# Cross attention with its values projected last and its heads run between the values' units, and an earlier step for the second mixer's head weights

### What does this kernel compute?

```python
def memory_cross_attention(h, mem_n, w_q, w_kv, w_o):      # h, mem_n: 256 x 2048
    q = (h @ w_q).reshape(B, S, 4, 128)
    kv = (mem_n @ w_kv).reshape(B, -1, 2, 4, 128)          # keys: first 512 columns, values: last 512
    k, v = kv[:, :, 0], kv[:, :, 1]
    s = jnp.einsum('bshd,bmhd->bhsm', q, k).astype(jnp.float32) * HEAD_DIM ** -0.5
    p = jax.nn.softmax(s, axis=-1).astype(v.dtype)
    o = jnp.einsum('bhsm,bmhd->bshd', p, v).reshape(B, S, MEM_WIDTH)
    return o @ w_o
...
        # second block: 8 heads, each a gated sum of a compressed, a selected and a window attention
        o_attn = nsa_attention(q, k_cmp, heads(zvc, G), k_sel, heads(zvs, G), k_win, heads(zvw, G), gates, ...)
        o_rec = rglru_block(zx, zy, ...)
        o = jnp.concatenate([rmsnorm(o_attn, attn_out_g[i]), rmsnorm(o_rec, rec_out_g[i])], axis=-1)
        h = h + rmsnorm(o @ w_out[i], mix_post_g[i])
```

### What was edited?

The key and value projection is taken apart: the keys' column block stays first, the queries follow, and the values' block comes last. The value units use the memory's activations as the stationary operand and the weights as the moving one, so that the values come out as tokens by features, and the transposes of them go; the norm's factor, now one per partition, is turned by two transposes into a column and applied when the values are evacuated. Scores, maximum, exponentials, weights and turns of the four heads run between the eight value units; the heads' value products follow the last unit. Buffers for the weights of all four heads replace two pairs. In the second mixer VectorE computes a head's weights at step s + 2 instead of s + 3. In the output projection the attention's statistic moves from the second to the fourth unit, TensorE no longer waits behind it for the variance, the first evacuation moves from the fourth step to the seventh, and the recurrence's sums are folded before the first unit of wo_r.

```diff
-PHASES = [..., ("w_ckv", 2, 8), ("w_cq", 1, 8), ("w_co", 4, 2),
+PHASES = [..., ("w_ck", 1, 8), ("w_cq", 1, 8), ("w_cv", 1, 8), ("w_co", 4, 2),
+M_SCORES = [1, 2, 3, 4]
...
# TensorE
-            def stat(name, src, bank=7):
+            def stat(name, src, bank=7, wait=True):
...
-                pe.wait_ge(var_ready, N[name] + 1)
+                if wait:
+                    pe.wait_ge(var_ready, N[name] + 1)
...
-            pe.wait_ge(proj_out, 8)
-            for n in range(2):
-                for j in range(4):
-                    h, kt = (4 * n + j) // 2, j % 2
-                    mm = pe.transpose(acc[:, 6 + n, j * P:(j + 1) * P],
-                                      HFc[:, MKV + 4 + h, kt * P:(kt + 1) * P], ident[:, :])
-                mm.then_inc(m_vtp, 1)
...
+            def v_unit(n, u):
+                s = n % SLOTS
+                pe.wait_ge(lo_done, n + 1)
+                for k in range(2):
+                    x = OPR[:, 2 * u + k, :, :]
+                    w_hi, w_lo = wh[:, s, k * NB:(k + 1) * NB], wl[:, s, k * NB:(k + 1) * NB]
+                    for t in range(2):
+                        hi, lo = x[:, 0, t * P:(t + 1) * P], x[:, 1, t * P:(t + 1) * P]
+                        pe.matmul(acc[:, 4 + t, :], hi, w_hi, start=u == 0 and k == 0, stop=False)
+                        pe.matmul(acc[:, 4 + t, :], hi, w_lo, start=False, stop=False)
+                        mm = pe.matmul(acc[:, 4 + t, :], lo, w_hi, start=False, stop=u == 7 and k == 1)
+                mm.then_inc(units_used, 1)
...
-            m_scores(0)
+            for u in range(8):
+                v_unit(PH["w_cv"]["u0"] + u, u)
+                if u == 0:
+                    pe.wait_ge(rstd_ready, N["mem"] + 1)
+                    for t in range(2):
+                        mm = pe.transpose(acc[:, 6, t * P:(t + 1) * P], RSTDM[:, t * P:(t + 1) * P], ident[:, :])
+                    mm.then_inc(m_ctp, 1)
+                if u - 3 in M_SCORES:
+                    m_turn(M_SCORES.index(u - 3))
+                if u in M_SCORES:
+                    m_scores(M_SCORES.index(u))
...
             for h in range(4):
-                if h + 1 < 4:
-                    m_scores(h + 1)
-                m_turn(h)
                 m_values(h)
-            pe.wait_ge(xs_lo, XS["catt"] + 4)
...
-                if n == 1:
-                    stat("attn", colsum)
+                if n == 3:
+                    stat("attn", colsum, wait=False)
...
                 if n == 1:
-                    stat("rec", colsum)
+                    pe.wait_ge(var_ready, N["attn"] + 1)
+                    stat("rec", colsum, wait=False)
# ScalarE
+            for u in range(8):
+                split(PH["w_cv"]["u0"] + u + LEAD, 0)
+                if u in M_SCORES:
+                    m_exp(M_SCORES.index(u))
+                if u - 3 in M_SCORES:
+                    h = M_SCORES.index(u - 3)
+                    act.wait_ge(m_tp, h + 1)
+                    act.activation(PTm[h], acc[:, 2 + h % 2, :], ACT.Copy).then_inc(m_pt, 1)
...
+            act.activation(HF[:, MV + 512:MV + 1024], acc[:, 5, :], ACT.Copy, scale=SM[:, 59:60]).then_inc(m_vnat, 1)
# VectorE
+            for u in range(8):
...
+                if u - 2 in M_SCORES:
+                    m_normalize(M_SCORES.index(u - 2))
+                if u in M_SCORES:
+                    m_max(M_SCORES.index(u))
+                split(PH["w_cv"]["u0"] + u + LEAD, 0)
...
+            dve.tensor_scalar(HF[:, MV:MV + 512], acc[:, 4, :], SM[:, 58:59], None, ALU.mult).then_inc(acc_free, 1)
...
             for s in range(84):
                 if s in STAGE_END:
                     evac_stage(STAGE_END[s], s)
-                if s - 3 in NSTART:
-                    n_weights(NSTART.index(s - 3))
+                if s - 2 in NSTART:
+                    n_weights(NSTART.index(s - 2))
                 if s in NSTART:
                     n_max(NSTART.index(s))
...
             ph = PH["wo_a"]
             for n in range(16):
-                if n % 4 == 3:
-                    c = n // 4
-                    dve.wait_ge(units_used, ph["u0"] + n + 1)
+                if n in (6, 7, 11, 15):
+                    c = (6, 7, 11, 15).index(n)
+                    dve.wait_ge(units_used, ph["u0"] + 4 * c + 4)
...
-                if n == 0:
+                if n == 1:
                     dve.wait_ge(n_of, 8)
                     fold("attn", HFc[:, OF + 4:OF + 8, :])
-                if n == 1:
+                if n == 4:
                     rstd("attn")
...
+            fold("rec", HFc[:, OF + 12:OF + 16, :])
             ph = PH["wo_r"]
             for n in range(16):
...
-                if n == 0:
-                    fold("rec", HFc[:, OF + 12:OF + 16, :])
                 if n == 1:
                     rstd("rec", RSTDM)
```

More of the change, by code:

```diff
@@ L58 @@
 NVEC = _n
-PHASES = [("w_in", 5, 8), ("w_in_b", 7, 8), ("w_out", 4, 8), ("w_ckv", 2, 8), ("w_cq", 1, 8), ("w_co", 4, 2),
+PHASES = [("w_in", 5, 8), ("w_in_b", 7, 8), ("w_out", 4, 8), ("w_ck", 1, 8), ("w_cq", 1, 8), ("w_cv", 1, 8), ("w_co", 4, 2),
           ("up", 22, 8), ("down", 4, 22), ("ff1_up", 22, 8), ("ff1_down", 4, 22),
@@ L264, in program @@
                                                        sem("d_inv"), sem("d_std"), sem("d_mix"))
-        m_vtp, m_vnat = sem("m_vtp"), sem("m_vnat")
+        m_ctp, m_col, m_vnat = sem("m_ctp"), sem("m_col"), sem("m_vnat")
         m_s, m_mx, m_p, m_pn, m_tp, m_pt, m_o = (sem("m_s"), sem("m_mx"), sem("m_p"), sem("m_pn"),
@@ L295, in t1_count @@
         def t1_count(g):
-            return g + 1 - (0 if g < 5 else 11 if g < 76 else 28)
+            return g + 1 - (0 if g < 5 else 11 if g < 18 else 12 if g < 76 else 29)
         def stat_bank(ph):
@@ L454, in _ @@
                      a["w_out"][256 * r:256 * r + 256, NB * c:NB * c + NB].rearrange("(k p) n -> p k n", p=P))
-            stream("w_ckv", *plain(a["w_ckv"]))
+            stream("w_ck", *plain(a["w_ckv"]))
             stream("w_cq", *plain(a["w_cq"]))
+            stream("w_cv", *plain(a["w_ckv"], NB))
             stream("w_co", *plain(a["w_co"]))
@@ L659, in _ @@
                     stat("mem", colsum)
-            gemm("w_ckv", lambda k: OPR[:, k, :, :], lambda u: pe.wait_ge(xs_lo, XS["mem"] + 16))
+            gemm("w_ck", lambda k: OPR[:, k, :, :], lambda u: pe.wait_ge(xs_lo, XS["mem"] + 16))
             gemm("w_cq", lambda k: HR[:, k, :, :], lambda u: pe.wait_ge(xs_lo, XS["cross"] + 2 * (u + 1)), cross=True)
-            pe.wait_ge(proj_out, 8)
-            for n in range(2):
-                for j in range(4):
-                    h, kt = (4 * n + j) // 2, j % 2
-                    mm = pe.transpose(acc[:, 6 + n, j * P:(j + 1) * P],
-                                      HFc[:, MKV + 4 + h, kt * P:(kt + 1) * P], ident[:, :])
-                mm.then_inc(m_vtp, 1)
-            mv = HF[:, MV:MV + 1024].rearrange("p (h t d) -> p h t d", h=4, t=2)
-            Pm = [S[:, 0:512], S[:, 512:1024]]
-            PTm = [S[:, 1024:1536], S[:, 1536:2048]]
+            mv = HF[:, MV:MV + 1024].rearrange("p (t h d) -> p h t d", t=2, h=4)
+            Pm = [S[:, 512 * h:512 * (h + 1)] for h in range(4)]
+            PTm = [HF[:, 8192 + 512 * h:8192 + 512 * (h + 1)] for h in range(4)]
+            def v_unit(n, u):
[10 more added lines that the diff above has]
+                mm.then_inc(units_used, 1)
             def m_scores(h):
+                if h == 0:
+                    pe.wait_ge(proj_out, 7)
                 if h >= 2:
@@ L689, in m_turn @@
                         mm = pe.transpose(acc[:, 2 + h % 2, kt * T + t * P:kt * T + (t + 1) * P],
-                                          Pm[h % 2][:, t * T + kt * P:t * T + (kt + 1) * P], ident[:, :])
+                                          Pm[h][:, t * T + kt * P:t * T + (kt + 1) * P], ident[:, :])
                 mm.then_inc(m_tp, 1)
@@ L697, in m_values @@
                 for kt in range(2):
-                    mm = pe.matmul(acc[:, 4 + h % 2, 0:T], mv[:, h, kt, :], PTm[h % 2][:, kt * T:(kt + 1) * T],
+                    mm = pe.matmul(acc[:, 6 + h % 2, 0:T], mv[:, h, kt, :], PTm[h][:, kt * T:(kt + 1) * T],
                                    start=(kt == 0), stop=(kt == 1))
                 mm.then_inc(m_o, 1)
-            pe.wait_ge(m_vnat, 2)
-            m_scores(0)
+            pe.wait_ge(acc_free, PH["w_cq"]["c0"])
+            for u in range(8):
[9 more added lines that the diff above has]
+                    m_scores(M_SCORES.index(u))
+            pe.wait_ge(acc_free, PH["w_co"]["c0"])
+            pe.wait_ge(m_vnat, 1)
+            pe.wait_ge(m_col, 1)
             for h in range(4):
-                if h + 1 < 4:
-                    m_scores(h + 1)
-                m_turn(h)
                 m_values(h)
-            pe.wait_ge(xs_lo, XS["catt"] + 4)
             gemm("w_co", *from_op(XS["catt"]))
@@ L833, in rope @@
                         pe.wait_ge(mask_loaded, 32)
```

(60 more changed lines are left out.)

### Where does the old version spend its time?

The page is one execution under the profiler, slowest core; times in us unless marked ns, Lnnn a source line. Parts: engine busy times, 40 slices in busy tenths (PEclk is TensorE's granted clock), DMA queues, the critical chain, the costliest instruction groups (busy, mean ns, idle before and its releaser), DMA issues.

```text
span 3480.0 us, 51874 instructions
## 1 busy us (share of the span) xinstructions
PE 3276.7 (94%) x19838; PEld 2905.3 (83%) x19838; DVE 2117.0 (61%) x2268; ACT 1576.1 (45%) x1873; POOL 89.3 (3%) x38
## 2 busy tenths in 40 slices
PE   8999988999999998999999989987879999999976
PEld 7989976888888886888888878977878888888865
DVE  5666665666665547555555458544785555555466
ACT  5445444554554434444444335435544444443343
POOL 0000200000000100000000000000010000000001
PEclk9999998999999999999999999988999999999988
DMA  7545553666666664666666655733446666655533
GB/s 248 176 146 164 163 164 98 192 187 187 187 187 191 189 187 133 193 193 187 188 188 190 189 169 158 206 92 91 133 133 187 191 188 187 187 189 190 188 124 103
DMA packets 321856, 595.63 MB, mean 171 GB/s; under 512 B 18276, under 2 KB 41988, under 8 KB 321732
## 3 DMA queue, kind: packets, MB, share of 16 engines
q1 hardware_dynamic: 313856, 587.27, 55.0%
q10 hardware_dynamic: 7876, 6.63, 0.6%
HBM read 591.70 MB, written 2.13 MB: 171 GB/s over the span
## 4 chain that ended last, share of the span: by engine, by line
PE 89%; DVE 6%; ACT 3%; issue 1%; DMA 0%; POOL 0%; ACTq 0%; POOLq 0%; DVEq 0%
PE acc L538 25%; PE acc L540 24%; PE acc L543 23%; PE acc L576 4%; PE acc L578 4%; PE acc L579 4%; DVE wl L1389 1%; ACT wh L966 1%; DVE T L1508 1%; DVE X L1513 0%; ACT OPR L1017 0%; DVE SM L1879 0%; ACT HF L1234 0%; ACT S L1234 0%; DVE RSTD L1467 0%
## 5 line engine op out<-in xcount | busy, mean ns | idle before, releaser
L1389 DVE TENSOR_TENSOR wl<-raw,wh 128x1024 fp32r<-128x1024 f32 x1112 | 1385.4, 1254 | 1146.9 <-ACT wh L966 1145.4
L966 ACT ACTIVATE wh<-raw 128x1024 fp32r<-128x1024 f32 x1112 | 1165.6, 1057 | 1388.7 <-PE acc L543 1090.2
L540 PEld LDWEIGHTS acc<-OPR,wl 128*128 128x128 f32 x5056 | 960.0, 190 | 211.4
L538 PE MATMUL acc<-OPR,wh 128*128 128x512 f32 x2692 | 1065.0, 401 | 47.4 <-DVE OPR L1491 40.4
L540 PE MATMUL acc<-OPR,wl 128*128 128x256 f32 x5056 | 1030.3, 280 | 0.0
L543 PE MATMUL acc<-OPR,wh 128*128 128x512 f32 x2364 | 939.5, 397 | 0.0
L538 PEld LDWEIGHTS acc<-OPR,wh 128*128 128x128 f32 x2692 | 517.9, 192 | 72.2 <-issue 37.5
L540 PEld LDWEIGHTS acc<-HR,wl 128*128 128x128 f32 x2208 | 414.8, 188 | 94.9
L538 PE MATMUL acc<-HR,wh 128*128 128x512 f32 x1138 | 447.0, 396 | 3.4 <-DVE T L1403 2.3
L543 PEld LDWEIGHTS acc<-OPR,wh 128*128 128x128 f32 x2364 | 445.8, 189 | 0.0
L540 PE MATMUL acc<-HR,wl 128*128 128x256 f32 x2208 | 439.7, 278 | 0.0
(11 more groups left out here) (304 smaller groups left out, 1903.3 us busy)
## 6 DMA issues: line engine op xcount, KB each, us to landing
raw<-in_w_up SPq DMA_DIRECT2D x176, 512.0 KB, 4.4
raw<-in_ff_w_gate SPq DMA_DIRECT2D x176, 512.0 KB, 3.7
raw<-in_ff_w_up SPq DMA_DIRECT2D x176, 512.0 KB, 4.3
raw<-in_ff_w_down SPq DMA_DIRECT2D x176, 512.0 KB, 3.7
raw<-in_w_in SPq DMA_DIRECT2D x170, 512.0 KB, 4.0
raw<-in_w_down SPq DMA_DIRECT2D x88, 512.0 KB, 3.7
raw<-in_w_out SPq DMA_DIRECT2D x64, 512.0 KB, 3.7
raw<-in_w_ple_gate SPq DMA_DIRECT2D x32, 512.0 KB, 3.7
```

The source lines that it names most:

```text
L538: pe.matmul(acc[:, b + t, :], wh[:, s, col:col + P], x, start=first, stop=False)
L540: mm = pe.matmul(acc[:, b + t, 0:T], wl[:, s, col:col + P], x[:, 0, :], start=False, stop=last and t % 2 == 0)
L966: act.activation(wh[:, s, :], raw[:, s, :], ACT.Copy).then_inc(hi_done, 1)
L1389: dve.tensor_tensor(wl[:, s, :], raw[:, s, :], wh[:, s, :].bitcast(F32), ALU.subtract)\
```

### How long did it take before?

| | |
|---|---|
| median of 3 runs | 3475.13 us (3467.72 to 3478.9) |
| the profiled execution's own time | 3482.28 us |
| its span | 3480.0 us |
| granted TensorE clock, mean | 0.967 |
| TensorE matmuls busy | 3276.7 us (94%) |
| VectorE busy | 2117.0 us (61%) |
| ScalarE busy | 1576.1 us (45%) |
| DMA, mean over the span | 171 GB/s |

### Faster or slower?

Faster: a run takes 1.8% less time than it did.

The changed kernel takes 3412.06 us, the median of 4 runs (3410.28 to 3413.14), against 3473.45 us for the kernel before (4 runs, 3467.72 to 3478.9). The ratio is 0.9823, with a 95% interval of 0.9806 to 0.984: 61.4 us less.

A forecast was written before the change was run, and what follows sets the result against it. The prediction took TensorE's idle time behind chains through other engines, not its matmuls, as the bound. Cross attention 20, second mixer 25 and output projection 4 sum to 49 us less, so 3426 us, between 3406 and 3446.

The forecast's parts named there:

- The first half: Where the change acts, the kernel is bound by TensorE standing still behind chains that run through the other engines.
- The second half: Where the change acts, the kernel is not bound by TensorE's matmuls.
- The cross attention: Of 37.5 us between the last query matmul and w_co, 18 remain and 19.5 go; taken as 20 us.
- The scores and turns: Cross attention: scores at most 1.9 us a head, 7.6 in all; turns 0.66 a head, 2.6; both remain.
- half a microsecond: Cross attention: the little that a warmer w_co returns, taking the gain from 19.5 to 20 us.
- the wait for the evacuation: Cross attention: an estimated 2.5 us remains for the values' evacuation.
- the four value products: Cross attention: the heads' values remain, at 1.3 us a head, 5.2 us.
- The mixer's heads: Second mixer: turns wait for VectorE's weights in 7 of 8 heads, 19.5 and 10.4 us; 24 to 25 go.
- 0.7 us of waiting at a head: Second mixer: the chain of maximum, exponentials and split still has to run, leaving about 0.7 us a head waiting.
- The output projection: Of 13.7 us at three statistics, the attention's mostly goes, the recurrence's partly, the last stays: 4 us gained.
- The waits at the three statistics: Output projection: TensorE waits 13.7 us at the three statistics, of which 4 us go.
- strongest way to a slower kernel: Head answers later than three prepared units last: TensorE waits at each head, loses 49 us and about 10 more; 3485 us.

### Why the time came inside the range, and more was gained than the sum said

The main cause: TensorE no longer stands idle behind chains through ScalarE and VectorE, and the time that went is larger than the waits, because the matmuls behind a wait had run at the lower clock. By the traces of the two kernels the cross attention brings 26.7 us, the mixer's heads 27.1 (2.2 of it at the last head's turn) and the output projection 10.3: 64.1 us, beside 61.4 between the medians. Some 36 us of it is idle time of TensorE that went (14.4, 17.5 and 4.1 us), and some 26 us is the same matmuls taking less time: 8.3 in the cross attention's heads, 2.3 in w_co behind them, 9.6 in the mixer's heads and 6.2 in the projection. The dropped value transposes are the other 1.7. Each part done alone brought its amount again: 26.6, 27.3 and 10.05 us in the traces.

What bounds the stretches: the forecast said TensorE's waits, not its matmuls. The first half held. With only the head weights moved one step earlier, VectorE's and ScalarE's busy times in the heads' stretch stayed what they were, and the stretch fell from 158.2 to 133.1 us. The second half failed: 9.6 of these 25.1 us came from the matmuls themselves, which took 120.6 us instead of 130.3.

The cross attention was forecast at 20 us and measured 26.7. The mechanism was right: with the heads put back behind the value units, 17.4 of the 26.7 us were lost again; the other 9.3 came from the order and the form of the value units. Two terms were mis-sized. The scores and turns were priced at 10.2 us, 7.6 of it from a pair of scores read at the lower clock. Among the units, four scores, four turns and the two small transposes of the norm's factor cost about 5.4 (27.7 us from the start of the first value unit to the end of the last turn, less 22.3 for the eight units). And w_co fell from 25.06 to 22.72 us as its clock went from 0.89 to 1.00, where the forecast had half a microsecond. The other terms held: 2.69 us for the wait for the evacuation against 2.5, and 5.16 us for the four value products against 5.2. The last is in part luck: the forecast read 1.30 us at one head, and the other three had taken 2.07 to 2.08.

The mixer's heads were forecast at 24 to 25 us, for the seven waits of the turns on the weights. They measured 27.1, but not by the forecast's terms. It left 0.7 us of waiting at a head; there remain 1.1 to 2.2 at five heads and 3.3 at the last, so that these waits fell from 29.9 to 12.0 us, 17.9 less and not 25. From the first maximum to the last all idle time fell by 15.3 us (28.0 to 12.6), and at the last turn by 2.2. The other 9.6 us came from the same 864 matmuls, 130.26 to 120.70 us, as the clock went from 0.87 to 0.95, a term that the forecast put at nothing. One error covered the other: that this term came near is luck.

The output projection was forecast at 4 us and measured 10.3. The waits at the three statistics were sized rightly: 13.7 us before, 9.1 after. All idle time in the stretch fell from 17.2 to 13.1 us, 4.1 less, since a new wait of 4.03 us came with the later first evacuation and 3.5 us of small waits went, neither of which was in the forecast. The failed step is the term that was left out, the clock: 862 matmuls fell from 115.79 to 109.59 us as it went from 0.90 to 0.94 or 0.95.

That the clock follows TensorE's idle time is shown for the mixer's heads by one run in which no chain was shortened. Ten matmuls of the identity, put ahead of each turn's wait in the kernel before, raised the clock of the heads from 0.87 to 0.93, brought the needed matmuls from 130.26 to 123.7 us, and shortened the stretch by 4.1 us net. For the cross attention and the projection there is no such run; there the higher clock is read beside the shorter waits. What a wait does to the matmuls behind it can be read in the kernel before:

```profile
2427.85 0.48 PE L804 MATMUL acc<-ident,S 128*128 128x128 f32 x1 [5.51 <-DVE S L1902]
...
2432.61 0.41 PE L579 MATMUL acc<-OPR,wl 128*128 128x256 f32 x1
2432.82 0.41 PE L576 MATMUL acc<-OPR,wh 128*128 128x256 f32 x1
...
2434.02 0.28 PE L576 MATMUL acc<-OPR,wh 128*128 128x256 f32 x1
2434.14 0.28 PE L578 MATMUL acc<-OPR,wh 128*128 128x256 f32 x1
```

Behind 5.51 us of idle time, matmuls of 256 columns start 0.21 us apart, which is the 1.2 GHz level; later they start 0.12 us apart, the 2.4 GHz level. The turns behind the other waits of 4.30 to 4.82 us also start 0.21 us apart. One head waited only 1.46 us, and its turn stayed at the higher level, 0.11 us apart:

```profile
2405.88 0.33 PE L804 MATMUL acc<-ident,HF 128*128 128x128 f32 x1 [1.46 <-DVE HF L1902]
2406.05 0.27 PE L805 MATMUL acc<-ident,HF 128*128 128x128 f32 x1
2406.16 0.27 PE L806 MATMUL acc<-ident,HF 128*128 128x128 f32 x1
```

So six of the seven heads that waited paid for the lower level, one by one. The Trainium skill, page "TensorE: Matmul & The Clock Gate", section "HAM oscillation — how this bites in real kernels", describes a loop in which each wait for a DMA lets the array fall to the lower level, so that the cost is paid at every turn of the loop. The six waits here agree with it, though they are for VectorE and not for a DMA.

The forecast's strongest way to a slower kernel, 3485 us, rested on VectorE and ScalarE bringing a head's answer so late that the three units split in advance would run out, and TensorE would wait for weights. In the changed kernel's cross attention TensorE had no wait between the first value unit and the end of the last, so the prepared units covered each answer.

### What carries over to other kernels?

Price a wait of TensorE by its own length and by the matmuls behind it: here 15.3 us less idle time in the heads brought 9.6 us more from the same matmuls, and 4.1 us less in the projection brought 6.2. Read the granted clock of the stretch, and compare it with a stretch of the same matmuls without waits. Where a chain through other engines must run, put the units that are independent of it between its steps, and do each step on the slower engines ahead of the split or evacuation that would hold it.

### What did the runs show of the hardware that was not expected?

Added work made a kernel faster: with 80 identity matmuls more it took 0.9984 of its time (0.9973 to 0.9994), since in the heads' stretch 13.1 of the 15.5 us that they added to TensorE's busy time fell into waits, and the matmuls that the kernel needs took 6.5 us less at the higher clock (0.93 against 0.87). And stretches repeated to a fraction of a microsecond between kernels that differ elsewhere: the heads took 158.22 and 158.24 us with the weights at their old step, and 133.34 and 133.08 with them one step earlier, so a change of 4 us that the timed runs of the whole kernel (3467.96 to 3482.18 us for the kernel before) hardly show can be read from the stretch.
